# Gate projections of a hybrid attention stage as products of 512 columns, with their two halves summed by VectorE

### What is the reference?

```python
def hybrid_mixer(x, cos, sin, w_in, sink_b, w_br_a, w_br_b, w_br_c, w_out):
    proj = x @ w_in                      # 256 x 1024 times 1024 x D_IN
    (qa, ka, va, qb, kb, vb, qc, kc, vc, qi, ki, wi, ga, gb, gc) = jnp.split(proj, splits, axis=-1)
    ...                                  # o_a, o_b, o_c: three kinds of attention of 8 heads each
    merged = (jax.nn.sigmoid(ga) * (o_a @ w_br_a)
              + jax.nn.sigmoid(gb) * (o_b @ w_br_b)
              + jax.nn.sigmoid(gc) * (o_c @ w_br_c))
    return merged @ w_out
```

### What was edited?

The 24 gate projections of each layer use `proj_wide` in place of `proj`. The bank then holds two halves of 256 columns. A new step "sum", which stands in the list right behind the next projection step, lets VectorE add the halves into the gate's tile in SBUF, and ScalarE takes the tanh of that tile in place. TensorE's wait for the bank is now for the sum, not for the tanh.

```diff
--- before.py
+++ after.py
@@ -210,8 +210,14 @@
         out.extend(ropes)
         ropes.clear()
 
+    summed = []
+
     def proj(*step):
         out.append(step)
+        out.extend(summed)
+        summed.clear()
+        if step[0] == "gate":
+            summed.append(("sum", step[1], step[2]))
         if step == ("va", 0):
             raw()
         else:
@@ -1530,7 +1536,7 @@
                         if s[0] == "feat":
                             pe.wait_ge(*at("roped_raw", key, s[1]))
                         elif s[0] == "gate":
-                            pe.wait_ge(*at("gate", key, s[1], s[2]))
+                            pe.wait_ge(*at("gate_sum", key, s[1], s[2]))
                         elif s[0] in ("vals", "va"):
                             pe.wait_ge(*at("values", key, s))
                         else:
@@ -1558,8 +1564,7 @@
                         proj(b[:, 0:T], i)
                         i += 1
                     elif s[0] == "gate":
-                        b = free_proj()
-                        proj(b[:, 0:T], i)
+                        proj_wide(free_proj(), i)
                         i += 1
                     elif s[0] == "index":
                         g = s[1]
@@ -2410,6 +2415,7 @@
                 i = first[key]
                 last = [None, None]
                 made_x = 0
+                gate_unit = {}
                 rounds = 0
                 n_top = {"t": 0}
 
@@ -2425,7 +2431,16 @@
                             made_x += 1
                     elif s[0] == "gate":
                         lows(3)
+                        gate_unit[s[1:]] = i
                         i += 1
+                    elif s[0] == "sum":
+                        _, bi, f = s
+                        b = proj_bank(("gate", bi, f))
+                        ve.wait_ge(*at("w_used", gate_unit[bi, f]))
+                        if (bi, f) == (0, 0):
+                            ve.wait_ge(*at("merged_v", key, "c", 7))
+                        ve.tensor_reduce(gates[bi % 2][:, f, :], b[:, :].rearrange("p (a t) -> p t a", a=2), AX, ALU.add).then_inc(
+                            *mark("gate_sum", key, bi, f))
                     elif s[0] == "rope":
                         name, f = s[1]
                         if f % 2 == 0:
@@ -2897,13 +2912,12 @@
                         i += 1
                     elif s[0] == "gate":
                         highs(3)
+                        i += 1
+                    elif s[0] == "sum":
                         _, bi, f = s
-                        ac.wait_ge(*at("w_used", i))
-                        if bi == 0 and f == 0:
-                            ac.wait_ge(*at("merged_v", key, "c", 7))
-                        ac.activation(gates[bi % 2][:, f, :], proj_bank(s)[:, 0:T], ACT.Tanh, scale=0.5).then_inc(
+                        ac.wait_ge(*at("gate_sum", key, bi, f))
+                        ac.activation(gates[bi % 2][:, f, :], gates[bi % 2][:, f, :], ACT.Tanh, scale=0.5).then_inc(
                             *mark("gate", key, bi, f))
-                        i += 1
                     elif s[0] == "raw":
                         r = ropes.index(s[1])
                         name, f = s[1]
```

### What does the profiler show before the change?

One profiled execution on the slowest core, in us unless ns is written; L12 is line 12 of the kernel. 1 busy time (PEld: TensorE's weight loads), 2 busy tenths in 40 slices (PEclk: granted clock), 3 DMA queues, 4 the chain that ended last, 5 costly groups with the idle time before them and its releaser, 6 DMA issues.

```text
span 2527.5 us, 37572 instructions
## 1 busy us (share of the span) xinstructions
PE 2423.1 (96%) x14966; PEld 1742.6 (69%) x14967; DVE 1411.4 (56%) x2508; ACT 893.4 (35%) x1570; POOL 318.2 (13%) x385
## 2 busy tenths in 40 slices
PE   7999999998999999998899999999999999999998
PEld 4664444443696444443488899988888889998887
DVE  6563323232665323232366786667677678676767
ACT  2251111111333111111144465454444446545443
POOL 0220001000001001000000123340010012344001
PEclk9989999999998999999999999999999999999999
DMA  9989999999887999999947563343743755344381
GB/s 396 379 339 418 420 419 419 420 419 419 288 301 299 420 420 419 420 419 419 398 145 263 166 192 129 130 166 132 268 167 126 272 165 185 127 139 168 127 273 51
DMA packets 246338, 710.44 MB, mean 281 GB/s; under 512 B 11794, under 2 KB 165138, under 8 KB 189586
## 3 DMA queue, kind: packets, MB, share of 16 engines
q1 hardware_dynamic: 243810, 704.94, 73.4%
q10 hardware_dynamic: 2352, 3.06, 0.4%
HBM read 705.46 MB, written 1.05 MB: 280 GB/s over the span
## 4 chain that ended last, share of the span: by engine, by line
PE 73%; DMA 14%; DVE 6%; issue 3%; ACT 2%; POOL 1%; SPq 0%; DVEq 0%; ACTq 0%; POOLq 0%
DMA ring<-in_e_w_up_dram 13%; PE w L1318 12%; PE y L1100 12%; PE w L1093 11%; PE w L1018 8%; PE w L1336 6%; PE w L1092 6%; PE w L1021 4%; DVE wsp L1714 2%; DMA ring<-in_ada_w_dram 2%; PE w L1299 2%; PE y L1372 1%; PE y L905 1%; PE w L1602 1%; ACT wsp L1704 1%
## 5 line engine op out<-in xcount | busy, mean ns | idle before, releaser
L1714 DVE TENSOR_TENSOR wsp<-ring,wsp 128x1024 fp32r<-128x1024 f32 x452 | 558.0, 1244 | 254.0 <-ACT wsp L1704 252.9
L1704 ACT CAST wsp<-ring 128x1024 fp32r<-128x1024 f32 x452 | 468.6, 1047 | 280.9 <-PE w L1093 99.6
L1318 PE MATMUL w<-ring,arena 128*64 128x512 f32 x2048 | 463.3, 600 | 47.1 <-DMA ring<-in_e_w_up_dram 47.0
L1318 PEld LDWEIGHTS w<-ring,arena 128*64 128x64 f32 x2048 | 149.6, 137 | 314.6 <-issue 308.2
L1093 PE MATMUL w<-hx,wsp 128*128 128x512 f32 x1344 | 348.2, 391 | 0.0
L1093 PEld LDWEIGHTS w<-hx,wsp 128*128 128x128 f32 x1344 | 246.8, 189 | 44.5
L1018 PE MATMUL w<-hx,wsp 128*128 128x256 f32 x1984 | 263.5, 286 | 3.6 <-ACT arena L2915 2.5
L1018 PEld LDWEIGHTS w<-hx,wsp 128*128 128x128 f32 x1984 | 245.8, 191 | 18.8 <-issue 12.1
L2268 DVE TENSOR_TENSOR ht<-w,ht 128x256 f32<-128x256 f32 x64 | 39.6, 618 | 373.9 <-ACT ht L2824 373.9
L1100 PE MATMUL y<-wsp,zsp 128*128 128x512 f32 x1008 | 245.2, 392 | 2.9 <-POOL zsp L3027 1.7
L2824 ACT ACTIVATE ht<-w 128x256 f32<-128x256 f32 x64 | 40.0, 626 | 583.9 <-PE w L1318 583.9
(11 more groups left out here) (357 smaller groups left out, 2937.7 us busy)
## 6 DMA issues: line engine op xcount, KB each, us to landing
ring<-in_e_w_gate_dram SPq DMA_DIRECT2D x128, 1024.0 KB, 13.6
ring<-in_e_w_up_dram SPq DMA_DIRECT2D x128, 1024.0 KB, 15.5
ring<-in_e_w_down_dram SPq DMA_DIRECT2D x112, 1024.0 KB, 13.6
ring<-in_ffn_in_dram SPq DMA_DIRECT2D x88, 1024.0 KB, 7.0
ring<-in_ada_w_dram SPq DMA_DIRECT2D x48, 1024.0 KB, 14.9
ring<-in_w_in_dram SPq DMA_DIRECT2D x48, 1024.0 KB, 5.3
ring<-in_ffn_out_dram SPq DMA_DIRECT2D x44, 1024.0 KB, 6.9
ring<-in_b_w_in_dram SPq DMA_DIRECT2D x12, 1024.0 KB, 12.1
```

The source lines that it names most:

```text
L1318: ins = pe.matmul(b[64 * c:64 * c + 64, :], xg[:, u, kc, x0:x0 + CAP], r4[:, k, :, 256 * c:256 * c + 256], start=kc == 0, stop=kc == KC - 1)
L1704: ac.copy(shaped(halves(i)[0], u.shape), u.cut(ring[:, u.piece % NSLOT, :])).then_inc(*mark("w_high", i))
L1714: ve.tensor_tensor(shaped(lo, u.shape), u.cut(ring[:, u.piece % NSLOT, :]), shaped(hi, u.shape).bitcast(F32), ALU.subtract).then_inc(*mark ...
```

### How long did it take before?

| what | value |
| --- | --- |
| time, median of 3 runs | 2530.16 us (2530.11 to 2530.2) |
| the profiled execution's own time, and its span | 2529.3 us, 2527.5 us |
| TensorE (PE) busy over the span | 96% |
| VectorE (DVE) busy | 56% |
| ScalarE (ACT) busy | 35% |
| GpSimd (POOL) busy | 13% |
| busy from 1484 to 1517 us (first gates of layer 0) | PE 33.0 us, DVE 31.3 us, ACT 24.7 us |
| busy from 1517 to 1563 us (heads of branch c) | PE 44.3 us, DVE 27.9 us, ACT 27.1 us |

### What happened to the run time?

Run time went up by 2.7%.

The changed kernel took 2596.78 us (median of 4 runs, 2596.04 to 2597.73) against 2530.14 us for the kernel before beside it: 1.0269 times as long, with a 95% interval of 1.0256 to 1.0281, or some 67 us more. The forecast was 2553 us, at most 2570 us. The profiled execution took 2596.04 us, its span is 2594.3 us.

The account below looks back on a forecast made before the run. TensorE was taken to set the hybrid stage's end. About 10 us per layer among the first eight gates plus 1 to 2 us for the other sixteen made about 23 us over two layers: 2553 us, range 2537 to 2570 us.

Parts of the forecast that it names:

- The gain on TensorE: Wide products in the hybrid stage's gate units: 0.08 us saved per unit, about 4 us over 48 units.
- The first eight gates: First eight gates of each layer: a stall, then a loop between ScalarE and VectorE, 10 us lost per layer.
- A first stall: Third gate of a layer: TensorE waits some 4 us for its bank, as the first sum stands behind a late low.
- a loop of 4.1 us per gate: Five more early gates: cast, low, sum, tanh, key spreading in turn, 4.1 against 2.9 us per gate, 6 us in all.
- the term for the other sixteen gates: Gates between softmax steps, where VectorE and ScalarE are shared: estimated 1 to 2 us lost per layer, net of the gain.
- VectorE's added work: One reduction on VectorE per gate unit, 0.69 us each, 33 us in all; no chance of its own.
- The strongest counter-case of the prediction: VectorE recovers its lead before each bank is needed, only TensorE's 4 us count: 2526 us; no chance of its own.

### Why the prediction had the direction and missed the size

**The main cause.** The change made TensorE wait for VectorE's sum before it uses a bank again, and ScalarE before its tanh, which stands ahead of the next weight cast; and it put that sum one projection step late in VectorE's list, right behind a low, the low half of a later weight. That low needs the cast which ScalarE makes right before the tanh, so cast, low, sum and tanh run one after the other. With the sum alone moved one projection step earlier, ahead of that low, and with all operations, both waits and ScalarE's order kept, the kernel took 2540.7 us in place of 2596.78 us, 12 us over the kernel before in place of 67. The sum's place in VectorE's order is thus worth 55 of the 67 us. Other moves gave little back: with the tanh alone put off by a step the kernel took 2585.98 us, because the bank still came free only behind cast, low and sum; with sum and tanh both a step earlier 2593.3 us, because the tanh then again came right behind the cast that its sum hung on. With the sum's place as in the change, each of the two waits is enough for most of the loss: ScalarE's wait, with the bank no longer released by VectorE, gave 2586.36 us, and the held bank, with ScalarE free and a copy of 0.15 us for the sum, 2571.86 us. The losses, 58 and 43 us, are therefore not parts that add up to 67; two lines of waiting run side by side, and taking away one leaves the other.

**The gain on TensorE was right.** 0.08 us per gate, 4 us in all, was forecast; with the wide products and no sum, which leaves the product of the high weights and the low tokens out of the gates, the kernel gained 4 us (2525.24 us, ratio 0.9985).

**The first eight gates were right.** A first stall of some 4 us and a loop of 4.1 us per gate were forecast, 10 us per layer together. The trace after shows a wait of 4.57 us, 4.22 us from low to low, and 11.3 us. The prediction took each engine to work its list strictly in order. The Trainium skill says so of ScalarE, VectorE and GpSimd ("PSUM — Partial Sum Buffer", section "Engine vs sequencer instructions": their queues are strict first in, first out). The trace agrees: VectorE stood idle for 1.23 us in front of a low whose cast was not there, with the sum right behind it.

**The step that failed is the term for the other sixteen gates.** It was set at 1 to 2 us per layer, net, as an estimate that no row carried. It measured 9.0 us among the heads of c and 12.4 us among those of a: 21.4 us per layer, 43 of the 67 us. The heads of b, without gates, took 49.46 us before and 49.48 us after. The chain of waits after, in the heads of c (start us, length us), shows what stood between a gate's product and its sum:

```profile
1553.39 1.12 DVE arena L2558 x8
...
1555.04 1.56 ACT arena L2965 x7
1556.60 0.94 ACT wsp L1709
...
1557.57 1.24 DVE wsp L1719
1558.81 0.61 DVE arena L2442
...
1559.46 2.82 PE w L1099 x6
```

A softmax step's maximum on VectorE (L2558), its exponentials on ScalarE (L2965), a weight cast on ScalarE (L1709), a low on VectorE (L1719), and then the sum (L2442): 6.1 us (1559.46 less 1553.39) in a line, from VectorE to ScalarE and back, and TensorE's wide product (L1099) starts when the sum ends. Before the change this line ran beside TensorE's other products: TensorE was idle for 1.7 us of the 49 us from 1514 to 1563 us, against 8.6 of 58 us after. The tanh that freed a bank then stood ahead of the softmax step in ScalarE's list. The prediction saw that both engines are shared there, but it did not walk through their order. VectorE's busy time in the heads of c before the change, 27.9 of 46 us, does not tell when it reaches an entry of its list: it started this sum 5.5 us after the gate's product had ended (1558.73 us, against 1552.88 plus 0.39), because the softmax step's and the cast's trip to ScalarE stood in between. With the sum moved one step earlier, the heads of c took 51.0 us and those of a 63.2 us in layer 0, together 1.6 us more than before the change in place of 21.4; the term of 1 to 2 us fits that order, not the one that was built.

**A part that the prediction left out: the clock.** Over the layer's hybrid stage TensorE was idle for 24.2 us more and busy for 8.8 us more, in spite of cheaper products. The granted clock was 0.82 from 1495 to 1500 us, during the first stall, 0.58 from 1500 to 1506 us, right after it, and 0.66 from 1559 to 1564 us, after a wait of 2.3 us, against 1.00 between (1506 to 1526 us) and after (1564 to 1573 us). So some 10 us per layer of slower TensorE came with the stalls; this is an estimate, the 8.8 us and the 2 us by which 24 wide products are cheaper.

**The rivals.** VectorE's added work, 48 reductions of 0.70 us with nobody waiting, cost 9 us (2540.08 us). Less the 4 us of the wide products that leaves 5 us, of the 12 us that the kernel with the sum moved still lost. Of these 12 us, 3.5 us stand among the first gates of layer 0, where its trace still shows a stall of 2.4 us at the third gate and then seven products in 3.07 us in place of 1.89. How much of the 12 us is work, stall or clock was not measured apart. The strongest counter-case of the prediction, that VectorE would recover its lead and only the 4 us would count, did not come about: even with the sum moved the kernel stays slower than before.

The range ended at 2570 us because one estimated term carried the sixteen gates with the widest room for error, and the range gave it hardly any.

### What carries over to other kernels?

When a change hands the release of a buffer, or an input, to another engine, don't stop at the price of the added operation; look for its place in that engine's list, and walk back over everything that stands before it, with each trip to a third engine. Here a copy of 0.15 us per gate in the wrong place cost 54 us in all, and 0.70 us per gate with nobody waiting 9 us. And when two waits lead to the same late operation, move that operation: one step earlier, the same sum gave back 55 of the 67 us with both waits kept, while each wait alone still cost 43 or 58 us.

### What did the runs show of the hardware that was not expected?

TensorE's clock fell not only after the longest stall. After the wait of 4.57 us seven products of 512 columns took 3.35 us, after one of 2.30 us again 3.25 us, and after another of 2.28 us in the same heads 1.89 us, as at full clock; both of these waits came right behind six small transposes. The granted clocks of 0.58 and 0.66 in the two slow stretches lie between the two levels of 1.2 and 2.4 GHz, that is, a part of each stretch ran at the lower one. The Trainium skill's "TensorE: Matmul & The Clock Gate" (section "What's actually happening") has an idle TensorE go to the lower level and come back when busy; the two slow stretches agree, and the third wait shows that the length of a wait alone did not settle it here.

A VectorE reduction of 512 to 256 columns took 0.68 us out of PSUM in the changed kernel and 0.70 us out of SBUF where it was added with nobody waiting: where the operand lay made a difference of 0.02 us.
